# One-hots of eight tokens on VectorE from paired 16-bit operands, in a four-layer encoder with retrieved experts

### What is the reference?

```python
def peer_mixer(x, w_q, sub_keys, u, v):          # u, v: (16384, 1024)
    q = (xt @ w_q).reshape(N, 8, 2, 128)
    s_top, i_top = lax.top_k(einsum('nhpd,hpkd->nhpk', q, sub_keys), 16)
    best, pos = lax.top_k(all sums of the two sides' scores, 16)
    experts = i_top[side 0] * 128 + i_top[side 1]   # at pos
    gates = softmax(best)
    h = gelu(einsum('tpkd,td->tpk', u[experts], x))
    return einsum('tpk,tpkd->td', gates * h, v[experts])
```

### Which lines change?

Eight tokens are handled at once, every other step. The numbers e1, e2 and the gates are stored as 16-bit numbers, each twice side by side (`e1p`, `e2p`, `gatep`), and so is the row 0 to 127 (`iota16`, 16-bit, not doubled), so that every operand of the comparison and of the gating is 16-bit with two neighbours innermost. The gating moves from GpSimd to VectorE (`gated`); the second gate part is written over the one-hot itself. In an even step VectorE does the one-hots of the next eight tokens after its split, in an odd step the gating and then the weighing of eight tokens (512 columns in place of 256). TensorE makes 16 matmuls after each even slab. GpSimd has nothing to do in stage A and only the split of H in stage B. At the kernel's start GpSimd makes `iota16` (one iota and one copy more).

```diff
+TB = 8
+GB = SEQ // TB
+GL = 2 * GB + 2
...
+            link(nc.gpsimd.iota(BIG0[:, 0:P], pattern=[[1, P]], base=0, channel_multiplier=0,
+                                allow_small_or_imprecise_dtypes=True))
+            link(nc.gpsimd.tensor_copy(iota16[:], BIG0[:, 0:P]))
...
-                for half in range(2):
-                    def g_step(i, s, k):
-                        pool.wait_ge(s_eq, k + (HALF * (2 * l + half) + 1))
-                        for q in range(2):
-                            g = gate2[:, q, bass.ds(i * 16 + 4 * s, 4)].unsqueeze(2).broadcast_to([P, 4, HALF])
-                            ins = nc.gpsimd.tensor_tensor(ohg[:, s % 2, q], oh2[:, s % 2], g, ALU.mult)
-                        ins.then_inc(s_ohg, 1)
...
+                pool.wait_ge(s_wlo, NCH * l + 1)
+
+                def w_step(i, s, k):
+                    if not (isinstance(k, int) and k == HALF - 1):
+                        split_w(k + 1, k + (NCH * l + 2), (s + 1) % 4)
+
+                steps(pool, HALF, w_step)
...
+            def pairs(v, n):
+
+                return v.rearrange("p (a b) -> p a b", b=2).unsqueeze(1).broadcast_to([P, TB, n // 2, 2])
+
+            def of_tokens(v, i, b, n):
+
+                t = bass.ds(i * 2 * TB + b * TB, TB)
+                return v[:, t, :].unsqueeze(2).broadcast_to([P, TB, n // 2, 2])
+
+            def one_hots(i, b, half, at):
+
+                dve.wait_ge(s_g, i * 2 + (at + b + 1))
+                k = ohg[:, b % 2, 1].rearrange("p t (a b) -> p t a b", b=2)
+                nc.vector.tensor_tensor(k, pairs(iota16[:, half * HALF:(half + 1) * HALF], HALF),
+                                        of_tokens(e2p, i, b, HALF), ALU.is_equal).then_inc(s_eq, 1)
+                nc.vector.tensor_tensor(oh1[:, b % 2].rearrange("p t (a b) -> p t a b", b=2), pairs(iota16[:], P),
+                                        of_tokens(e1p, i, b, P), ALU.is_equal)
+
+            def gated(i, b, eq):
+
+                dve.wait_ge(s_eq, i * 2 + (eq + b + 1))
+                k = ohg[:, b % 2, 1].rearrange("p t (a b) -> p t a b", b=2)
+                nc.vector.tensor_tensor(ohg[:, b % 2, 0].rearrange("p t (a b) -> p t a b", b=2), k,
+                                        of_tokens(gatep[:, 0], i, b, HALF), ALU.mult)
+                nc.vector.tensor_tensor(k, k, of_tokens(gatep[:, 1], i, b, HALF), ALU.mult).then_inc(s_ohg, 1)
+
+            def weigh(i, b, half, at):
+
+                dve.wait_ge(s_g, i * 2 + (at + b + 3))
+                v = H[:, half * HALF:(half + 1) * HALF, bass.ds(i * 2 * TB + b * TB, TB)]
                 nc.vector.scalar_tensor_tensor(
-                    out=v, in0=ps[:, 6 + s % 2, 0:4 * HALF].rearrange("p (t j) -> p j t", t=4),
+                    out=v, in0=ps[:, 6 + b % 2, :].rearrange("p (t j) -> p j t", t=TB),
                     scalar=1.0 / GATE_SCALE, in1=v, op0=ALU.mult, op1=ALU.mult).then_inc(s_hm, 1)
...
+                gT = ps[:, 7, 0:SEQ].unsqueeze(2).broadcast_to([P, SEQ, 2])
+                link(nc.vector.tensor_scalar(gatep[:, 0], gT, GATE_SCALE, None, ALU.mult))
+                mark(nc.vector.tensor_copy(e2p[:], ps[:, 6, SEQ:2 * SEQ].unsqueeze(2).broadcast_to([P, SEQ, 2])))
+                nc.vector.tensor_copy(e1p[:], ps[:, 6, 0:SEQ].unsqueeze(2).broadcast_to([P, SEQ, 2])).then_inc(s_hm, 1)
+                nc.vector.scalar_tensor_tensor(out=gatep[:, 1], in0=gT, scalar=GATE_SCALE, in1=gatep[:, 0],
+                                               op0=ALU.mult, op1=ALU.subtract).then_inc(s_hm, 1)
...
                     one_hots(0, 0, half, at)
+                    gated(0, 0, eq)
                     dve.wait_ge(s_cev, (PH + HALF) * l + PH + HALF // 2 * (half + 1))
 
                     def g_step(i, s, k):
-                        last = isinstance(k, int) and k == HALF - 1
+
+                        b, more = s // 2, not (isinstance(k, int) and k >= HALF - 2)
+                        j, c = (i, 1) if b == 0 else (i + 1, 0)
                         split_slab(k + (n0 + 1), n0 + s + 1)
...
+                        if s % 2 == 0:
+                            if more:
+                                one_hots(j, c, half, at)
+                        else:
+                            if more:
+                                gated(j, c, eq)
+                            weigh(i, b, half, at)
...
+            def g_product(i, b, oh, at):
+
+                pe.wait_ge(s_ohg, i * 2 + (oh + b + 1))
+                pe.wait_ge(s_hm, i * 2 + (at + b + 1))
+                for t in range(TB):
+                    o = ps[:, 6 + b % 2, t * HALF:(t + 1) * HALF]
                     for q in range(2):
-                        ins = nc.tensor.matmul(o, oh1[:, s % 2, t, :], ohg[:, s % 2, q, t, :],
+                        ins = nc.tensor.matmul(o, oh1[:, b % 2, t, :], ohg[:, b % 2, q, t, :],
                                                start=q == 0, stop=q == 1)
                 ins.then_inc(s_g, 1)
...
-                            if with_g:
-                                g_product(i, s, NCH * l - HALF, (NCH + 2) * l - HALF)
+                            if with_g and s % 2 == 0:
+                                g_product(i, s // 2, 2 * GB * l - GB, GL * l - GB)
```

More of the change, by code:

```diff
@@ L149, in build @@
         ident = sb("ident", [P, P])
-        iota = sb("iota", [P, P])
+        iota = sb("iota", [P, TOPK])
+        iota16 = sb("iota16", [P, P], F16)
         prm = sb("prm", [P, NPRM])
[L152 to L157, removed]
+        e1p = sb("e1p", [P, SEQ, 2], F16)
+        e2p = sb("e2p", [P, SEQ, 2], F16)
+        gatep = sb("gatep", [P, 2, SEQ, 2], F16)
+        oh1 = sb("oh1", [P, 2, TB, P], F16)
+        ohg = sb("ohg", [P, 2, 2, TB, HALF], F16)
         nur = sb("nur", [P, 2 * P], F32R)
@@ L326, in _ @@
                                          base=0, pattern=[[-1, P]], channel_multiplier=1))
-            nc.gpsimd.iota(iota[:], pattern=[[1, P]], base=0, channel_multiplier=0,
+            nc.gpsimd.iota(iota[:], pattern=[[1, TOPK]], base=0, channel_multiplier=0,
                            allow_small_or_imprecise_dtypes=True).then_inc(s_const, 1)
@@ L646, in _ @@
                 u_steps(EXP_AT, HALF)
-                act.wait_ge(s_hm, (NCH + 2) * l + 2)
+                act.wait_ge(s_hm, GL * l + 2)
                 u_steps(HALF, NCH)
@@ L659, in _ @@
                     j0 = half * HALF
-                    act.wait_ge(s_hm, (NCH + 2) * l + 2 + j0 + HALF)
+                    act.wait_ge(s_hm, GL * l + 2 + (half + 1) * GB)
                     for s in range(2):
@@ L1023, in split_w @@
                 nc.vector.tensor_tensor(xlo[:, s, :], chunk(k), xhi[:, s, :], ALU.subtract).then_inc(s_wlo, 1)
[L1025 to L1034, removed]
@@ L1088, in _ @@
                     gate(L, tt)
[L1089 removed]
+                g0 = GL * l
                 dve.wait_ge(s_g, g0 + 2)
[L1091 to L1096 removed]
+                gT = ps[:, 7, 0:SEQ].unsqueeze(2).broadcast_to([P, SEQ, 2])
[4 more added lines that the diff above has]
+                                               op0=ALU.mult, op1=ALU.subtract).then_inc(s_hm, 1)
                 dve.wait_ge(s_hm, g0 + 2)
@@ L1100, in _ @@
                     n0 = (L["u"] + HALF, L["v"])[half]
-                    at = g0 + half * HALF
+                    at, eq = g0 + half * GB, 2 * GB * l + half * GB
                     if half == 1:
@@ L1104, in _ @@
                     one_hots(0, 0, half, at)
+                    gated(0, 0, eq)
                     dve.wait_ge(s_cev, (PH + HALF) * l + PH + HALF // 2 * (half + 1))
                     def g_step(i, s, k):
-                        last = isinstance(k, int) and k == HALF - 1
+                        b, more = s // 2, not (isinstance(k, int) and k >= HALF - 2)
+                        j, c = (i, 1) if b == 0 else (i + 1, 0)
                         split_slab(k + (n0 + 1), n0 + s + 1)
-                        if not last:
-                            if s < 3:
-                                one_hots(i, s + 1, half, at)
-                            else:
-                                one_hots(i + 1, 0, half, at)
-                        weigh(i, s, half, at)
+                        if s % 2 == 0:
[5 more added lines that the diff above has]
+                            weigh(i, b, half, at)
                     steps(dve, HALF, g_step)
@@ L1468, in v_step @@
                         row_step(k + n0, n0 + s, s, 0, isinstance(k, int) and half == 0 and k == 0, False)
-                        if half == 0:
-                            g_product(i, s, NCH * l + HALF, (NCH + 2) * l + HALF)
+                        if half == 0 and s % 2 == 0:
+                            g_product(i, s // 2, 2 * GB * l + GB, GL * l + GB)
                     steps(pe, HALF, v_step, first=half == 0)
```

18 lines of the change are left out of this document (removed).

### What does the profiler show before the change?

One profiled execution on the slowest core, in us unless ns is written; L12 is line 12 of the kernel. 1 busy time (PEld: TensorE's weight loads), 2 busy tenths in 40 slices (PEclk: granted clock), 3 DMA queues, 4 the chain that ended last, 5 costly groups with the idle time before them and its releaser, 6 DMA issues.

```text
span 4431.8 us, 84335 instructions
## 1 busy us (share of the span) xinstructions
PE 4116.9 (93%) x27816; PEld 3609.1 (81%) x27816; DVE 3217.4 (73%) x4953; ACT 1798.7 (41%) x2579; POOL 2273.4 (51%) x1744
## 2 busy tenths in 40 slices
PE   8999999899889999889998999988999999998899
PEld 7788997678779999667776999966777799997677
DVE  5267499985467499996567657999655375699975
ACT  5243433344443434334443433333444343333344
POOL 1048667840327866880222686688200058668830
PEclk9599999999999999999999999999999699999999
DMA  5044444445424544445531444444554144444454
GB/s 195 29 153 156 161 161 148 141 161 192 154 93 155 169 153 160 141 139 185 175 129 58 162 165 155 162 140 140 176 180 152 44 162 165 156 163 143 139 171 170
DMA packets 180301, 659.57 MB, mean 149 GB/s; under 512 B 20039, under 2 KB 20039, under 8 KB 179680
## 3 DMA queue, kind: packets, MB, share of 16 engines
q1 hardware_dynamic: 179552, 653.87, 43.5%
q0 software_dynamic: 640, 4.29, 0.3%
HBM read 657.03 MB, written 1.05 MB: 148 GB/s over the span
## 4 chain that ended last, share of the span: by engine, by line
PE 70%; DVE 12%; POOL 8%; issue 7%; ACT 2%; DVEq 1%; POOLq 0%; ACTq 0%
PE ps L1136 22%; PE ps L1138 21%; PE ps L1137 21%; DVE lo L693 4%; DVE oh L1030 4%; POOL lo L427 3%; POOL ohg L444 3%; DVE oh L1032 2%; ACT hi L469 2%; PE ps L1410 1%; POOL xlo L437 1%; PE ps L1279 1%; PE ps L1271 1%; PE ps L1399 1%; DVE big L923 1%
## 5 line engine op out<-in xcount | busy, mean ns | idle before, releaser
L469 ACT CAST hi<-raw 128x1024 fp32r<-128x1024 f32 x1243 | 1273.1, 1050 | 1109.7 <-PE ps L1138 1060.7
L693 DVE TENSOR_TENSOR lo<-raw,hi 128x1024 fp32r<-128x1024 f32 x967 | 1326.8, 1372 | 540.5 <-PE ps L1138 530.6
L1136 PE MATMUL ps<-xhi,hi 128*128 128x256 f32 x4632 | 1348.6, 291 | 57.4 <-POOL lo L427 54.4
L1137 PE MATMUL ps<-xlo,hi 128*128 128x256 f32 x4632 | 1319.1, 285 | 0.0
L1138 PE MATMUL ps<-xhi,lo 128*128 128x256 f32 x4632 | 1317.8, 284 | 0.0
L444 POOL TENSOR_TENSOR ohg<-oh,gate 128x256 f16<-128x256 f16 x1024 | 1098.8, 1094 | 424.0 <-DVE oh L1032 424.0
L1136 PE MATMUL ps<-hi,xhi 128*128 128x512 f32 x2656 | 1066.9, 402 | 147.1 <-POOL xlo L437 120.0
L1138 PE MATMUL ps<-hi,xlo 128*128 128x512 f32 x2656 | 1037.1, 390 | 0.0
L1137 PE MATMUL ps<-lo,xhi 128*128 128x512 f32 x2656 | 1036.9, 390 | 0.0
L1136 PEld LDWEIGHTS ps<-xhi,hi 128*128 128x128 f32 x4632 | 895.9, 193 | 72.0 <-POOL lo L427 63.4
L1137 PEld LDWEIGHTS ps<-xlo,hi 128*128 128x128 f32 x4632 | 897.7, 194 | 0.0
(11 more groups left out here) (198 smaller groups left out, 2824.3 us busy)
## 6 DMA issues: line engine op xcount, KB each, us to landing
raw<-in_stream SPq DMA_DIRECT2D x1243, 512.0 KB, 3.2
big<-in_sk POOLq DMA_DIRECT2D x4, 1024.0 KB, 7.8
resid<-in_x SPq DMA_DIRECT2D x2, 512.0 KB, 3.8
out<-resid SPq DMA_DIRECT2D x1, 1024.0 KB, 4.0
prm<-in_prm POOLq DMA_DIRECT2D x1, 59.0 KB, 5.2
big<-in_wup POOLq DMA_DIRECT2D x1, 34.0 KB, 7.6
```

Of the source, the lines that this page charges most:

```text
L469: nc.scalar.copy(hi[:, base % HI, :], raw[:, k, :]).then_inc(s_hi, 1)
L693: nc.vector.tensor_tensor(lo[:, base % LO, :], raw[:, base % RAW, :], hi[:, base % HI, :], ALU.subtract).then_inc(s_lo, 1)
L1136: nc.tensor.matmul(out_, lh, rh, start=start, stop=False)
L1137: nc.tensor.matmul(out_, lh, rl, start=False, stop=False)
```

### What were the times without the change?

| | |
|---|---|
| median of 3 runs | 4432.65 us |
| profiled execution, span | 4431.8 us |
| PE (matmul) busy | 4116.9 us, 93%, 27816 matmuls |
| DVE (VectorE) busy | 3217.4 us, 73% |
| POOL (GpSimd) busy | 2273.4 us, 51% |
| ACT (ScalarE) busy | 1798.7 us, 41% |
| granted TensorE clock | 0.970 of full, mean |

### Faster or slower?

Run time went down by 4.6%.

The changed kernel took 4228.79 us (median of 4 runs, 4227.62 to 4229.28) beside 4433.32 us for the kernel before on the same chip: ratio 0.9538, interval 0.9524 to 0.9551, 204.5 us or 4.6% less. The forecast was 4227.

A forecast was written before the change was run, and what follows sets the result against it. TensorE, busy 93%, was taken as the bound, waiting in stage B on a VectorE–GpSimd ring. Per layer 2.5 + 44.9 + 4.2 = 51.6 us, four layers 206.4, less 0.65, gave 4227 us; forecast's own range 4195 to 4262, whole range to 4310.

The forecast's parts named there:

- stage A: Second half of each layer's u slabs, with one-hot products; step forecast at 3.16 us, from 3.20.
- stage B: First half of each layer's v slabs, with one-hot products; step forecast at 3.03 us, from 3.742.
- VectorE's load: VectorE's work per step with paired 16-bit operands: 2.24 us, or 2.79 in stage B beside GpSimd.
- The first rival: VectorE's 16-bit pairs give no rate, one column a cycle: 2.90 us per step, time 4341 us; chance 0.15.
- TensorE's steps: A burst of 16 product matmuls every other step costs 0.56 us, 0.28 per step: 3.16 in stage A, 3.03 in stage B.
- The loss beside GpSimd: In stage B VectorE loses 0.60 us per free us of GpSimd: 0.55 per step for a 0.91 us split.
- partial overlap: VectorE and GpSimd block each other only in part, 0.60 us lost per GpSimd us, against an exclusive lock.
- rival of the lock: GpSimd's whole split shuts VectorE out: 3.15 us per step in stage B, time 4257 us; chance 0.14.
- The edges: Gains where stages start and end: 1.5 + 1.2 + 1.5 = 4.2 us per layer; kernel start costs 0.65 once.
- C's start: Start of the second half of v, without products: TensorE's 1.56 us of waiting goes, 1.5 us gained per layer.
- Contention charged for every VectorE instruction: Slower rival: any nearby GpSimd read costs each VectorE instruction; 4.29 us per step in stage B, 4553 us; chance 0.04.
- The sign for L693 in B: VectorE's slab split L693 should take under 1.6 us in stage B, and 1.22 in stage A.

The follow-up runs named there:

- e1: Not a run: a kernel number per token, compared with the row 0 to 127 to make the 1024-column one-hot; no time of its own.
- e2: Not a run: a kernel number per token, from which the 512-column one-hot that is gated is made; no time of its own.
- e1p: Not a run: the changed kernel's buffer holding e1 as 16-bit numbers, each twice side by side; no time of its own.
- e_plain16: Changed kernel with one 16-bit element read over and over instead of the doubled pairs; 4310.51 us, ratio 0.9739.
- e_one_part: Changed kernel with only the first of two gate parts multiplied, 8 matmuls per product instead of 16; 4175.98 us, ratio 0.9415.
- e_four: Changed kernel with four tokens per product instead of eight, pairs and gating on VectorE kept; 4256.75 us, ratio 0.9607.
- e_move_only: Kernel before, 32-bit and four tokens, with gatings moved from GpSimd to VectorE and the two one-hots' order turned round; 4338.45 us, ratio 0.9791.
- e_double_split: Changed kernel with GpSimd's split of H in stage B done twice; 4284.23 us, ratio 0.9668.
- e_gap: Changed kernel with the first one-hots and gatings placed before VectorE's split of H at stage B's start; 4223.79 us, ratio 0.9524.
- after_again: Changed kernel without an edit, run again beside the kernel before; 4228.63 us, ratio 0.9535.
- e_gap_act: e_gap with one ScalarE copy of e1 and e2 out of PSUM instead of two VectorE copies; 4216.58 us, ratio 0.9508.

### Why was the prediction right, point by point?

**VectorE's load.** 512 paired columns were put at 0.34 us from start to start against bounds of 0.34 and 1.02; the trace gives 0.34 (800.57 to 800.91). e_plain16 shows the alternative, 0.60, and what it costs here. The first rival's mechanism was real and its time near what the experiment gave (4341 predicted with 0.55 of loss, "about 4310" with less; 4310.51 measured).

The Trainium skill, "Vector Engine (DVE) Microarchitecture Reference", 5.1 Performance modes, says two results a cycle for 16-bit sources and destination with innermost step 1, and one for a two-source instruction that reads one element again and again. The trace agrees in both: 512 paired columns took 0.42 us, one element read over and over 0.68.

**TensorE's steps.** A was put at 3.16 and is 3.15; B was put at 3.03 and is 3.03. The burst of 16 was put at 0.56, of which eight matmuls are 0.24: the eight that e_one_part took away were worth 0.234.

**The loss beside GpSimd.** This was the mis-sized term, and it decided nothing. I had VectorE lose 0.55 us per step in B. In the steady part of the changed kernel it loses none that the groups can show:

```profile
L693 DVE TENSOR_TENSOR lo<-raw,hi 128x1024 fp32r<-128x1024 f32 x40 | 49.0, 1226 | 27.9 <-PE ps L1157 27.9
L443 POOL TENSOR_TENSOR xlo<-big,xhi 128x256 fp32r<-128x256 f32 x40 | 45.2, 1130 | 75.9 <-ACT xhi L655 75.9
...
L1040 DVE TENSOR_TENSOR oh<-iota,e1p 128x1024 f16<-128x1024 f16 x20 | 13.7, 685 | 0.0
...
L1047 DVE TENSOR_TENSOR ohg<-ohg,gatep 128x512 f16<-128x512 f16 x20 | 8.4, 418 | 0.0
```

These are the groups of 760 to 880 us. Every VectorE instruction has its free duration, and GpSimd's split has grown to 1.13. What decides who pays is which instruction started first, and the changed kernel shows both orders. The first two lines are from the steady part, the last two from the end of the same stage, about 85 us later:

```profile
804.17 0.68 DVE L1040 TENSOR_TENSOR oh<-iota,e1p 128x1024 f16<-128x1024 f16 x1
804.23 1.23 POOL L443 TENSOR_TENSOR xlo<-big,xhi 128x256 fp32r<-128x256 f32 x1 [2.30 <-ACT xhi L655]
...
888.93 0.74 POOL L443 TENSOR_TENSOR xlo<-big,xhi 128x256 fp32r<-128x256 f32 x1 [2.60 <-ACT xhi L655]
888.99 1.23 DVE L1040 TENSOR_TENSOR oh<-iota,e1p 128x1024 f16<-128x1024 f16 x1
```

Started 0.06 us ahead of the split, L1040 takes 0.68 and the split 1.23. Started 0.06 us behind it, L1040 takes 1.23 and the split 0.74. VectorE has a gap in both places (its last slab split had waited 0.77 and 0.29 us for TensorE), so having room isn't what protects it. A split costs VectorE between nothing and about 0.55 us. When the split starts is set by ScalarE's cast, as its row says.

The other kernels fit. In e_four the split is under way when L1038 starts, and in all 39 steps from 760 to 880 us L1038 takes about 0.83 instead of 0.28: the full 0.55 that I had put, and TensorE still waits for nothing. In e_move_only and e_plain16 VectorE is full, the phase drifts, and both orders occur: 0.36 and 0.42 per step on average. In e_double_split it is 0.51 per split. The weighing, which reads PSUM and only one tile of SBUF, never grew:

```profile
807.41 0.73 POOL L437 TENSOR_TENSOR xlo<-big,xhi 128x256 fp32r<-128x256 f32 x1 [1.42 <-ACT xhi L649]
807.47 0.41 DVE L1042 SCALAR_TENSOR_TENSOR big<-ps,big 128x256 f32 x1
```

This is e_move_only, and 0.73 to 0.74 is the split's duration in most of its steps there. So the 0.91 of the earlier trace rows wasn't free: VectorE's L1032 ran from 711.00 to 711.83, into the split at 711.51. With 0.74 the ratio from the kernel before would be 1.26 / (1.18 + 0.74) = 0.66. A ratio per us is the wrong form, though: 0.66 × 0.74 = 0.49 is an average over meetings of which each costs something between 0 and 0.55. Had the 16-bit rate been missing, the 0.55 would have put the forecast some 30 us too high (4341 against the 4310.5 of e_plain16).

The Trainium skill, "SBUF — State Buffer", Who interferes with whom, says that issue order decides which of the two engines blocks, and that VectorE instructions with two inputs in SBUF are the ones that meet GpSimd's reads. The traces agree, with 0.68 against 1.23 for L1040 and 0.41 for the weighing. It also says that the first one holds the shared port pair for its whole instruction. Here the second waits a little less than that: 0.55 us behind a split of 0.74; and GpSimd's split takes 1.78 in e_move_only where it starts just behind VectorE's slab split, 1.04 more than alone, and the slab split takes 1.13 from start to start. So the prediction's "partial overlap" was an exclusion with unequal outcomes, and its rival of the lock had the mechanism nearly right and the price wrong.

**The edges.** By landmarks of layer 0, from the transposes (495.47, now 496.40) to the first v slab are 212.6 and now 208.0 us, −4.6; from there to C's first matmul 241.3 and now 195.0, −46.3. I had 51.6 per layer in sum and the two give 50.9. C's start gave its 1.5 as expected. B's start did not: the 0.55 and 0.46 went, and 0.97 for the second slab's split came in their place, which I had passed over. At A's start the wait for product 0 fell from 2.53 to 1.64, which I had left unpriced.

One edge term was misread, and the near hit of the sum is partly luck. I took the 1.50 us by which product 1 came late in the kernel before for a wait for the gating. Its row at 506.38 has no wait in brackets. TensorE was busy all the time and ran at a lower clock:

```profile
504.99 0.41 PE L1138 MATMUL ps<-xhi,lo 128*128 128x256 f32 x1
505.20 0.41 PE L1136 MATMUL ps<-xhi,hi 128*128 128x256 f32 x1
...
506.94 0.28 PE L1138 MATMUL ps<-xhi,lo 128*128 128x256 f32 x1
507.06 0.28 PE L1136 MATMUL ps<-xhi,hi 128*128 128x256 f32 x1
```

Matmuls start 0.21 us apart in the first pair and 0.12 in the second. The changed kernel has the same slow stretch in layer 0, and a wait of 0.49 for the slab's split besides: its product 1 comes 8.32 us after product 0, 2.01 more than the usual 6.31. So the −1.50 became +0.51. What made up for it is the wait for product 0 (−0.89) and A's longer fourth steps, which I had not seen: they make A's steps give 62 × (3.222 − 3.153) = 4.3 us in place of 2.5. The sum −4.6 came out near the −4.0 put for it by errors of both signs.

The start of the kernel cost 0.61 (ScalarE's first scaling of the norm at 7.43 instead of 6.82), put at 0.65.

**Against the rivals.** Contention charged for every VectorE instruction shows nowhere. Exclusion does show in the changed kernel, at B's start (the gatings of 0.97 and the split of 1.76) and at its end, but it costs VectorE 0.55 at most per split, and 2.24 + 0.55 stays under TensorE's 3.03. TensorE's waits on GpSimd's L437, 0.4 to 0.5 us in each of 248 steps, are gone, which was the sign named beforehand. The sign for L693 in B (under 1.6) was met in the steady part, 1.23 as in A, and missed at B's start, 1.76.

### What carries over to other kernels?

When two engines are full in turn and a third waits, work out each engine's own step first and then ask which ends last after the change; here three numbers (2.24, 3.03, 3.15) gave the steps, and the time to within 2 us with some luck at the edges. For a two-input VectorE instruction that broadcasts one number per row, store it twice side by side in 16 bits: the pair doubles the rate, the 16 bits alone bring nothing. Then look at the edges of each stage for work queued behind a wait that it doesn't need; here that was worth another 12 us (0.3%) for two small edits, some 3 us of it by the clock; the third, at the kernel's start, could not be told from nothing. And before a late instruction is booked as a wait, look for the wait in its row and at the granted clock of the stretch.

### What did the runs show of the hardware that I had not expected?

The price of two engines meeting depends on which instruction starts first. The same VectorE instruction took 0.68 us when it started 0.06 us ahead of GpSimd's split and 1.23 when it started 0.06 us behind it, in one kernel. In the steady part of B the loss was nothing in the changed kernel and 0.55 per step in e_four.

The granted clock differed at one edge. After product 0 of layer 0, ahead of which TensorE had stood idle for 1.6 to 2.5 us, the granted clock of the stretch from 502 to 505 us was 0.64 in the kernel before, 0.58 in the changed kernel and 1.00 in e_gap, whose order up to there is the same. It was 1.00 as well in the second profile of the changed kernel itself (after_again), so this isn't a property of the edit. At 0.5 TensorE runs at 1.2 GHz and at 1.00 at 2.4, so the first two stretches were partly at the lower level. These are the stretches of the kernel before, the changed kernel and e_gap:

```profile
502.00:505.00 3.00, 3.00 (x21) 3.00 (x19) 2.76 (x4) 0.00 (x0) 2.18 (x2) 0.64 0.36 116
```

```profile
502.00:505.00 3.00, 2.51 (x23) 2.39 (x20) 3.00 (x5) 0.19 (x1) 0.00 (x0) 0.58 0.35 87
```

```profile
502.00:505.00 3.00, 2.26 (x29) 2.14 (x30) 3.00 (x5) 0.72 (x1) 0.00 (x0) 1.00 0.18 25
```

Where the clock falls there, product 1 comes 1.3 to 1.5 us later (8.24 to 8.41 against 6.91 to 6.99). By the profiled executions it fell in all four layers of the kernel before, in two of the four in the changed kernel (both profiles) and in e_gap, and in none of e_gap_act, where TensorE stands idle 0.45 to 0.52 us ahead of product 0 instead of 1.64 to 1.72. So the order of e_gap_act seems to spare the clock as well as the wait; four layers of one execution don't show that it always does. What settles whether the clock falls after the longer wait I can't tell from these runs.
